# Preparing the next head pair inside the scan of the current one, in a recurrent mixing stage

## What was changed

The preparation becomes a class whose steps can be placed one by one. The first pair is still prepared in a block of its own, with the same eight banks. The steps of pairs 1 to 3 are placed between the jobs of the scan of the pair before. There they share two PSUM banks in turn; the other six form three regions of two banks, which all jobs of both directions use in turn, and TensorE waits until the job three places earlier has been taken out. The preparation's temporaries live in slots 2 to 4 of the weight ring, so 14 of the 16 modulation panels use slots 0 and 1 alone. R, the bonus and two temporaries of a pair lie in the buffers of the pair before; the small carries have two buffers. In the out block the first panel is multiplied before the squares' sums, and the rounding of a later weight panel on ScalarE comes after the panels.

```diff
@@ -117,18 +117,18 @@
+    def add(self, *pieces, split=True, row=PW, n_slot=SLOTS):
+        self.place(pieces, (pieces[0][0].shape[0] // P, row, sum(src.shape[1] for src, _ in pieces)), split, n_slot)
...
+class RwkvPrep:
+    def __init__(self, nc, g, hp, f, low, par, restart, temps, banks):
+        nm = f"rw{hp}_"
+        self.nc, self.g, self.hp, self.f, self.low, self.par, self.restart = nc, g, hp, f, low, par, restart
+        self.banks = banks
+        self.shared = banks[1] is banks[0]
+        self.low_done = g.sem(nm + "decay_logits")
...
+        temp = lambda i: temps[:, i * TA:(i + 1) * TA]
+        self.kk, self.ic, self.cs = temp(0), temp(1), temp(2)
+        self.sg = (temp(3), temp(4))
+        self.ex = ((temp(5), temp(6), temp(7)), (temp(3), temp(2), temp(4)))
+        self.sq = temp(6)
+        self.col = lambda name, i=hp: g.cols[:, g.col[name] + i:g.col[name] + i + 1]
+        self.hc = slice(hp * P, (hp + 1) * P)
+        self.lat, self.ctx = slice(TC, TA), slice(0, TC)
+    def decay(self, pe, d):
+        e = slice(64 * d, 64 * (d + 1))
+        x, y = self.banks[d]
+        if d and self.shared:
+            pe.wait_ge(self.sig_done, d)
+        w = self.par.w2[e, self.hc]
+        self.nc.tensor.matmul(x[:], w, self.low.wl[e, self.lat], start=True, stop=True)
+        self.nc.tensor.matmul(y[:, 0:TC], w, self.low.wl[e, self.ctx], start=True, stop=True).then_inc(self.low_done, 1)
...
+    def head_sums(self, pe):
+        x, y = self.banks[3]
+        if self.shared:
+            pe.wait_ge(self.sig_done, 3)
+        pe.wait_ge(self.sq_ready, 1)
+        self.nc.tensor.matmul(x[:], self.g.headsum[:], self.sq[:, self.lat], start=True, stop=True)
+        self.nc.tensor.matmul(y[:, 0:TC], self.g.headsum[:], self.sq[:, self.ctx], start=True, stop=True).then_inc(self.sums_done, 1)
+    def bonus_sums(self, pe):
+        pe.wait_ge(self.sig_done, 3)
+        pe.wait_ge(self.bounded, 1)
+        pe.wait_ge(self.bonus_in, 1)
+        self.nc.tensor.matmul(self.banks[0][0][:], self.g.headsum[:], self.f.terms, start=True, stop=True).then_inc(self.sums_done, 1)
...
+    def root(self, act):
+        act.wait_ge(self.bounded, 1)
+        self.nc.scalar.activation(self.sq, self.sq, ACT.Ln).then_inc(self.logged, 1)
+        act.wait_ge(self.logged, 1)
+        self.nc.scalar.activation(self.sq, self.sq, ACT.Exp, scale=-0.5).then_inc(self.root_done, 1)
+    def exps(self, act, d):
+        f, (e0, e1, e2) = self.f, self.ex[d]
+        end, mid = (CH - 1, CH // 2 - 1) if d == 0 else (0, CH // 2)
+        b3 = self.cs.rearrange("c (b t) -> c b t", t=CH)
+        act.wait_ge(self.exps_in, d + 1)
+        self.nc.scalar.activation(f.pc[:, d, :].unsqueeze(2), b3[:, :, end:end + 1], ACT.Exp, scale=-DECAY)
+        self.nc.scalar.activation(f.pm[:, d, :].unsqueeze(2), b3[:, :, mid:mid + 1], ACT.Exp, scale=-DECAY)
+        self.nc.scalar.activation(f.pn[:, d, :].unsqueeze(2), b3[:, :, mid:mid + 1], ACT.Exp, scale=DECAY).then_inc(self.exps_out, 1)
+        if d == 0:
+            act.wait_ge(self.keys_normed, 1)
+        act.wait_ge(self.exps_out, 4 * d + 1)
+        self.nc.scalar.activation(e1, e0, ACT.Exp, scale=DECAY).then_inc(self.exps_out, 1)
+        self.nc.scalar.activation(e2, e2, ACT.Exp, scale=-DECAY).then_inc(self.exps_out, 1)
+        act.wait_ge(self.exps_out, 4 * d + 2)
+        self.nc.scalar.activation(e0, e0, ACT.Exp, scale=-DECAY).then_inc(self.exps_out, 1)
...
+    def accumulate(self, dve, d):
+        V, sg, (e0, e1, e2) = self.nc.vector, self.sg[d], self.ex[d]
+        blocks = lambda x: x.rearrange("c (b t) -> c b t", t=CH)
+        o = slice(None, None, 1 if d == 0 else -1)
+        mid = CH // 2 - 1 if d == 0 else CH // 2
+        dve.wait_ge(self.sig_done, d + 1)
+        if d:
+            dve.wait_ge(self.exps_out, 1)
+        self.step.link(dve, V.tensor_tensor_scan(self.cs[:, o], self.restart[:], sg[:, o], 0.0, ALU.mult, ALU.add))
+        b3 = blocks(self.cs)
+        self.step.link(dve, V.tensor_tensor(blocks(e0), b3, b3[:, :, mid:mid + 1].to_broadcast([P, TA // CH, CH]), ALU.subtract))
+        V.tensor_tensor(e2, e0, sg, ALU.subtract).then_inc(self.exps_in, 1)
+    def keys(self, dve):
+        V, f = self.nc.vector, self.f
+        dve.wait_ge(self.sig_done, 3)
+        self.step.link(dve, V.tensor_scalar(f.less, self.ic, 1.0, self.col("k_a"), ALU.subtract, ALU.mult))
+        self.step.link(dve, V.scalar_tensor_tensor(f.k, f.less, 1.0, f.k, ALU.add, ALU.mult))
+        V.scalar_tensor_tensor(f.terms, f.r, self.col("r_k"), f.k[:, self.lat], ALU.mult, ALU.mult).then_inc(self.bonus_in, 1)
+    def norm_keys(self, dve):
+        V = self.nc.vector
+        dve.wait_ge(self.root_done, 1)
+        V.tensor_tensor(self.kk, self.kk, self.sq, ALU.mult).then_inc(self.keys_normed, 1)
+        dve.wait_ge(self.keys_normed, 1)
+        V.scalar_tensor_tensor(self.ic, self.kk, -1.0, self.ic, ALU.mult, ALU.mult).then_inc(self.keys_ready, 1)
...
+    def scale_rows(self, dve, d):
+        V, f, (e0, e1, e2) = self.nc.vector, self.f, self.ex[d]
+        dve.wait_ge(self.keys_ready, 1)
+        dve.wait_ge(self.exps_out, 4 * d + 2)
+        self.step.mark(V.tensor_tensor(f.Bh[:, d], self.ic, e1, ALU.mult))
+        dve.wait_ge(self.exps_out, 4 * d + 4)
+        self.step.mark(V.tensor_tensor(f.R[:, d], f.r, e0[:, self.lat], ALU.mult))
...
+def rwkv_prepare(nc, g, f, low, par, restart, temps):
+        acc = [tmp.enter_context(nc.psum_tensor(f"rw0_p{i}", [P, T], F32)) for i in range(8)]
+        prep = RwkvPrep(nc, g, 0, f, low, par, restart, temps, [acc[2 * i:2 * i + 2] for i in range(4)])
...
+def rwkv_scan(nc, g, hp, f, tri, prep_of):
@@ -1265,14 +1356,16 @@
         E = [E0, E1]
-        bank = [[[tmp.enter_context(nc.psum_tensor(f"{nm}q{d}{r}{b}", [P, T], F32)) for b in range(2)] for r in range(2)] for d in range(2)]
-        region = {"SB": 0, "SK": 1, "SR": 0, "KT": 1, "M0": 0, "BT": 1, "AKV": 1, "T1": 0, "M1": 1, "N1": 0, "T2": 1, "M2": 0, "N2": 1,
-                  "T3": 0, "M3": 1, "N3": 0, "T4": 1, "AT": 0, "N4": 1, "XA": 0, "XV": 1, "ZA": 0, "ZV": 1, "YA": 0, "YV": 1,
-                  "G": 0, "H": 1, "RP": 0, "Y": 0}
+        bank = [[tmp.enter_context(nc.psum_tensor(f"{nm}q{r}{b}", [P, T], F32)) for b in range(2)] for r in range(3)]
+        prep_banks = [tmp.enter_context(nc.psum_tensor(f"{nm}p{b}", [P, T], F32)) for b in range(2)]
+        prep = prep_of([prep_banks] * 4) if prep_of else None
+        turns = [("SB", 0), ("SK", 0), ("SB", 1), ("SK", 1), ("SR", 0), ("KT", 0), ("SR", 1), ("KT", 1), ("V", 0)]
+        turns += [(job, d) for job in pe_jobs[4:] for d in range(2)]
+        region = {turn: i % 3 for i, turn in enumerate(turns)}
         head = lambda h: slice(HD * h, HD * (h + 1))
         chunk = lambda s: slice(CH * s, CH * (s + 1))
-        part = lambda d, name, b, n=NB // 2: bank[d][region[name]][b][:, 0:n * CH].rearrange("p (s t) -> p s t", t=CH)
-        cell = lambda d, name, h, i, n: bank[d][region[name]][i // n][head(h), (i % n) * CH:(i % n + 1) * CH]
+        part = lambda d, name, b, n=NB // 2: bank[region[name, d]][b][:, 0:n * CH].rearrange("p (s t) -> p s t", t=CH)
+        cell = lambda d, name, h, i, n: bank[region[name, d]][i // n][head(h), (i % n) * CH:(i % n + 1) * CH]
         eye = lambda h: g.ident[head(h), head(h)]
@@ -1303,7 +1396,20 @@
+            def bank_free(name, d):
+                i = turns.index((name, d)) - 3
+                if i < 0:
+                    return
+                name, d = turns[i]
+                if name == "V":
+                    pe.wait_ge(v_turned, 1)
+                elif name in act_jobs:
+                    act(d, name)
+                else:
+                    dve(d, name)
             def run(name, d):
+                bank_free(name, d)
                 if name == "SB":
@@ -1397,7 +1503,7 @@
                     for h in range(2):
-                        last = mm(bank[d][1][h][head(h), 0:HD], GT[d][head(h), s], S[d][head(h), s], start=True, stop=True)
+                        last = mm(bank[region[name, d]][h][head(h), 0:HD], GT[d][head(h), s], S[d][head(h), s], start=True, stop=True)
                 elif name == "Y":
@@ -1411,14 +1517,24 @@
                 run("SK", d)
+            if prep:
+                prep.decay(pe, 0)
             for d in range(2):
...
                 run("KT", d)
-            dve(0, "SR")
+            bank_free("V", 0)
             for h, s in both_heads(NB // 2):
-                last = mm(cell(0, "SR", h, s, NB // 2), f.v[head(h), chunk(s)], eye(h), start=True, stop=True)
+                last = mm(cell(0, "V", h, s, NB // 2), f.v[head(h), chunk(s)], eye(h), start=True, stop=True)
             last.then_inc(v_placed, 1)
             for job in pe_jobs[4:]:
+                if prep and job == "BT":
+                    prep.decay(pe, 1)
+                elif prep and job == "AKV":
+                    prep.gate(pe)
+                elif prep and job == "T1":
```

(183 more changed lines are left out.)

19 lines of the change are left out of this document (6 added, 13 removed).

## The computation

```python
def rwkv_prepare(u, w0, w2, a0, a2, g2, k_k, k_a, r_k):
    r, k, v, wl_f, wl_b, al, gl_f, gl_b = split_cols(u, RWKV_SPLITS)
    def decay(wl, w0_d, w2_d):
        w_log = -jax.nn.softplus(-(w0_d + jnp.tanh(wl) @ w2_d)) - 0.5
        return heads(jnp.exp(-jnp.exp(w_log)))
    iclr = jax.nn.sigmoid(a0 + al @ a2)
    kk = heads(k * k_k)
    kk = kk / jnp.maximum(jnp.linalg.norm(kk, axis=-1, keepdims=True), 1e-12)
    k_mod = heads(k * (1.0 + (iclr - 1.0) * k_a))
    bonus = (jnp.sum(r * k_mod * r_k, axis=-1, keepdims=True) * v).reshape(B, T, -1)
    ...
def rwkv7_scan(r, w, k, v, a, b, s0):
    def step(S, inp):
        r_t, w_t, k_t, v_t, a_t, b_t = inp
        sa = jnp.einsum('bhvk,bhk->bhv', S, a_t)
        S = S * w_t[:, :, None, :] + sa[..., None] * b_t[:, :, None, :] + v_t[..., None] * k_t[:, :, None, :]
        return S, jnp.einsum('bhvk,bhk->bhv', S, r_t)
```

## The kernel as it stood

| what | value |
|---|---|
| time, median of 3 runs | 3268.77 us (3268.39 to 3279.97) |
| the profiled execution's own time | 3283.76 us |
| its span in the profile | 3281.9 us |
| mean granted clock of TensorE | 0.938 |
| TensorE busy | 2906.7 us, 89% |
| VectorE busy | 1175.2 us, 36% |
| ScalarE busy | 907.1 us, 28% |
| GpSimd busy | 782.2 us, 24% |
| the recurrent part, first preparation to last out block | about 409 to 1060 us |

### One profiled run, no edit

How to read it: one execution, slowest core, us unless ns; L and a number is a source line. 1 busy time by engine, 2 the same in 40 slices (tenths; PEclk the granted TensorE clock), 3 DMA queues, 4 the chain that set the end, 5 groups by cost and what they waited for, 6 DMA issues and landing times. The chain is left out here.

```text
span 3281.9 us, 54673 instructions
## 1 busy us (share of the span) xinstructions
PE 2906.7 (89%) x24557; PEld 2258.3 (69%) x24557; DVE 1175.2 (36%) x1726; ACT 907.1 (28%) x1522; POOL 782.2 (24%) x218
## 2 busy tenths in 40 slices
PE   6978878787877798898989999997899999899998
PEld 4755767677676553233359998896788877678887
DVE  2343454545444420010156467645211113421111
ACT  3132032222322311000034534544322222232221
POOL 3321230303031100000023223221344433334443
PEclk8988988888888889999999999998899999999999
DMA  6111201010102269999932221122123322223231
GB/s 242 61 45 43 84 3 55 3 55 3 55 3 86 77 249 427 426 427 427 422 125 69 78 78 65 54 76 77 65 93 99 98 88 85 77 77 98 95 103 52
DMA packets 171628, 397.58 MB, mean 121 GB/s; under 512 B 9551, under 2 KB 99636, under 8 KB 146036
## 3 DMA queue, kind: packets, MB, share of 16 engines
q1 hardware_dynamic: 170416, 390.70, 32.5%
q10 hardware_dynamic: 980, 3.40, 0.3%
HBM read 387.71 MB, written 4.19 MB: 119 GB/s over the span
## 5 line engine op out<-in xcount | busy, mean ns | idle before, releaser
L179 POOL TENSOR_TENSOR weight_ring_lo<-weight_ring,weight_hi 128x2048 fp32r<-128x2048 f32 (+1 forms) x144 | 661.2, 4592 | 1999.4 <-ACT weight_hi L168 1959.6
L168 ACT CAST weight_hi<-weight_ring 128x2048 fp32r<-128x2048 f32 (+1 forms) x144 | 271.2, 1885 | 681.6 <-PE mlp_o L213 246.5
L213 PE MATMUL a_o<-weight_hi,latT_hi 128*128 128x512 f32 x576 | 178.2, 432 | 2.5 <-PEq L3002 2.5
L213 PE MATMUL a_o<-weight_ring_lo,latT_hi 128*128 128x512 f32 x576 | 159.6, 400 | 0.0
L213 PE MATMUL a_o<-weight_hi,latT_lo 128*128 128x512 f32 x576 | 157.9, 396 | 0.0
L213 PE MATMUL mlp_o<-weight_hi,mlp_hid_hi 128*128 128x512 f32 x512 | 138.8, 393 | 9.8 <-issue 9.8
L213 PEld LDWEIGHTS a_o<-weight_hi,latT_hi 128*128 128x128 f32 x576 | 133.3, 273 | 17.5 <-issue 8.7
L2878 DVE TENSOR_TENSOR x<-x,mlp_o 128x512 f32<-128x512 f32 x64 | 44.0, 688 | 280.6 <-PE mlp_o L213 280.6
L213 PEld LDWEIGHTS a_o<-weight_ring_lo,latT_hi 128*128 128x128 f32 x576 | 134.8, 270 | 8.9
L213 PEld LDWEIGHTS a_o<-weight_hi,latT_lo 128*128 128x128 f32 x576 | 134.4, 270 | 8.1
L2863 DVE TENSOR_TENSOR mlp_hid<-mlp_hid,mlp_h 128x512 f32<-128x512 f32 x64 | 41.2, 685 | 271.7 <-ACT mlp_hid L2838 271.7
(11 more groups left out here) (567 smaller groups left out, 5843.5 us busy)
## 6 DMA issues: line engine op xcount, KB each, us to landing
weight_ring<-in_mlp_w SPq DMA_DIRECT2D x64, 1024.0 KB, 5.1
weight_ring<-in_a_wqkv SPq DMA_DIRECT2D x36, 1024.0 KB, 5.1
weight_ring<-in_w_up SPq DMA_DIRECT2D x32, 1024.0 KB, 20.7
weight_ring<-in_w_gate SPq DMA_DIRECT2D x31, 1024.0 KB, 21.6
weight_ring<-in_w_down SPq DMA_DIRECT2D x31, 1024.0 KB, 20.8
weight_ring<-in_w_mod SPq DMA_DIRECT2D x24, 1024.0 KB, 7.8
weight_hi_spare<-in_w_up SPq DMA_DIRECT2D x12, 1024.0 KB, 20.1
weight_hi_spare<-in_w_gate SPq DMA_DIRECT2D x12, 1024.0 KB, 22.5
```

The source lines that it names most:

```text
L168: self.nc.scalar.copy(self.view(self.hi[:, q % 2], p, True), self.view(self.slots[self.slot[p]], p, True)).then_inc(self.hi_ready, 1)
L179: self.nc.gpsimd.tensor_tensor(self.view(self.lo[:, s], p, True), self.view(self.slots[s], p, True), self.view(self.hi[:, q % 2], p, True) ...
L213: last = nc.tensor.matmul(dst, left(a, HK * r + k), right(b, k), start=(r + a + b + k == 0), stop=(r == 1 and a == 1 and k == HK - 1))
```

## On the chip

Faster: a run takes 1.4% less time than it did.

| | before | after |
|---|---|---|
| time, median | 3270.91 us | 3224.78 us (3221.83 to 3229.45) |
| ratio, 95% interval | | 0.9859 (0.9843 to 0.9876) |
| profiled execution: time, span | 3283.76, 3281.9 us | 3229.45, 3227.7 us |
| mean granted clock | 0.938 | 0.949 |

The account below looks back on a forecast made before the run. TensorE was taken to bound the scan, and a VectorE, ScalarE and GpSimd chain the exposed preparation. Per pair 32 + 1.2 - 4.7 - 1.5 - 1 = 26 us, 78 us for three: 3190 us, range 3168 to 3220.

Parts of the forecast that it names:

- out blocks: Out stage: only two of four panels are loaded ahead, the rest land behind it; 1 us allowed for each pair.
- preparations of pairs 1 to 3 off the path: Ahead of each scan: three of four preparations, exposed in full, leave the path, each worth 32 us.
- late drains: In the scan: 1.5 us allowed for each pair for the three regions being taken out late.
- VectorE's and ScalarE's share: In the scan: most of VectorE's 23.5 us of preparation fits gaps where it waits for TensorE, longest shown 11.7 us.
- The matmuls: In the scan: the preparation's nine matmuls add some 4.7 us to TensorE's bound, priced by the shortest durations.
- The clock: At the scan's opening: following a busy stretch avoids the slow clock and saves some 1.2 us more.
- The named way to a slower kernel: In-order VectorE and ScalarE hold back drains, each scan grows over 33 us, about 3290 us; chance of slower 0.04.

Follow-up runs that it names:

- the second profile of the changed kernel: The changed kernel, unchanged, profiled again on one chip beside the kernel before: span 3222.7 us, ratio 0.984 (0.9824 to 0.9857).
- the second profile of the kernel before: The kernel before, unchanged, profiled once more on one chip beside the changed kernel: span 3270.4 us.

## Looking back

### Why the prediction was right in direction and too high in size

The kernel is faster by 1.4% because three of four preparations, in which TensorE mostly waited, left the path: with two of the three put back into blocks of their own it took 3267.8 us against 3264.7 us of the kernel before. The gain is 46 us (51 on a second chip) and not 78: of the 93 us of preparation that left the path 45 come back, 23 of them in the scans, 15 in the out blocks between the scans and 7 behind. The largest miss is in the out blocks, which keep only two of their four weight panels loaded ahead: they got longer by 15 us where 3 were forecast. The next is in the scans, 23 us where 15 were forecast, as the preparation's matmuls cost TensorE more there than was counted.

The sum, from two profiled executions on one chip that are 47.7 us apart (rows rounded):

| term | predicted, us | traced, us |
|---|---|---|
| preparations of pairs 1 to 3 off the path | -3 x 32 = -96 | -93.0 |
| out blocks of pairs 0 to 2, from the first matmul to that of the next block | +3 x 1 = +3 | +15.1 |
| scans of pairs 0 to 2 (4.7 of matmuls, 1.5 of late drains, less 1.2 of clock) | +3 x 5 = +15 | +23.3 |
| scan of pair 3 | 0 | +3.4 |
| last out block to the projection | 0 | +4.3 |
| all else | 0 | -0.9 |
| sum | -78 | -47.7 |

- The exposed preparation was read rightly. It took 29 to 33 us a pair, with TensorE idle for most of it, and it is gone: in the changed kernel the scans of pairs 1 and 2 begin 1.5 to 1.6 us behind the out block's last matmul.
- That VectorE's and ScalarE's share fits into the scan was right. Where VectorE had a gap of 11.7 us it still waits 3.3 us for TensorE. The 1.5 us allowed for late drains did not show: in the scans of pairs 0 to 2 TensorE is idle for 20.2 us in all before and 20.8 after, while its busy time grows by 22.7. Three PSUM regions instead of four cost nothing that shows: scans without a preparation took 109.3 to 112.0 us with three and 108.2 to 111.1 us with four. So pair 3's 3.4 us lie within the spread of such scans and are left unexplained.
- The matmuls were mis-sized: 4.7 us counted, 7.0 us traced (four steps of about 1.48 us and one of about 1.06 us). The prediction priced a 512-column matmul by one record, 0.59 us, and each float32 matmul leaves two records one behind the other; the row's count, 16 for 8 matmuls, said so. It accounts for nearly all of the 7 to 8 us by which a scan with a preparation is longer: with all nine matmuls issued twice, 6.0 us more of them in a scan, the three scans grew by another 5.0 to 6.4 us, while pair 3's scan, which has none, did not grow.
- The clock gave nothing back that counts. The prediction took it that an opening behind a busy stretch runs at the full clock and saves 1.2 us. The first four groups of pair 1's scan take 7.30 us before and 7.29 after, and pair 2's 7.07 after. The out block's end is no busy stretch: the windows around the start of pair 2's scan in the changed kernel (the scan's first matmul is at 714.45 us, 1.5 us behind the out block's last work) show TensorE busy for 1.68 of the 4.40 us ahead, and then the lower of the two clock levels, 0.50 of 2.4 GHz, over the scan's first 2.85 us:

```profile
core 0: us, PE busy (x) PEld busy (x) DVE busy (x) ACT busy (x) POOL busy (x), PEclk, DMA share, GB/s
710.00:714.40 4.40, 1.68 (x32) 1.15 (x26) 1.97 (x4) 1.15 (x2) 0.00 (x0) 0.95 0.90 296
714.45:717.30 2.85, 2.85 (x54) 2.85 (x56) 0.00 (x0) 1.24 (x1) 0.00 (x0) 0.50 0.46 165
717.30:720.30 3.00, 3.00 (x106) 3.00 (x104) 1.08 (x3) 0.00 (x0) 1.81 (x1) 0.98 0.02 5
```

- The step that failed most was the out block: 1 us was allowed for each, and the three got longer by about 2, 3 and 10 us, 12 more than allowed. Panels 2 and 3 start to load only when panels 0 and 1 are used, and TensorE waits 1.4 and 1.8 us for them. Ahead of pair 3 the block is longer still: SyncE has seven loads to issue there where it had four, each of the first four as a slot comes free and the last three behind them. The queue's timeline there and TensorE's next scan matmul, from the second profile of the changed kernel, and then the queue's in the second profile of the kernel before, where the next block's first matmul is at 880.13 us:

```profile
839.65 13.39 SPq L156 DMA_DIRECT2D weight_ring<-in_w_mod  x6
853.08 2.95 SPq L156 DMA_DIRECT2D weight_ring<-in_w_out  x1
...
857.09 2.82 PE L1415 MATMUL rws_q<-rw_A,rw_Bh 64*64 64x64 f32 x48 [5.03 <-PEq L3159]
```

```profile
870.97 3.86 SPq L156 DMA_DIRECT2D weight_ring<-in_w_mod  x3
876.21 1.75 SPq L156 DMA_DIRECT2D weight_ring<-in_w_out  x1
```

  In all six traces with the change the scan of pair 3 begins 1.05 to 1.15 us behind the last of these seven issues. No run changes their number, so that they end this block is read from the traces and not shown by a run.

- The last out block was not in the sum at all. The change moves ScalarE's rounding of a weight panel behind the modulation panels, and with it one of the two subtractions that GpSimd makes from rounded weight panels. Before, the first of them ran at the block's start; now both run at its end. From GpSimd's timeline before (two rows; the block's first matmul is at 1032.46 us), and from VectorE's and GpSimd's after (the block's first matmul is at 968.68 us):

```profile
1034.46 4.52 POOL L179 TENSOR_TENSOR weight_ring_lo<-weight_ring,weight_hi 128x2048 fp32r<-128x2048 f32 x1 [65.75 <-ACT weight_hi L168]
1048.66 4.50 POOL L179 TENSOR_TENSOR weight_ring_lo<-weight_ring,weight_hi 128x2048 fp32r<-128x2048 f32 x1 [9.68 <-ACT weight_hi L168]
```

```profile
985.03 4.52 DVE L1769 TENSOR_TENSOR latT<-rwo_yc 128x512 f32<-128x512 f32 x1
989.85 3.95 DVE L1780 TENSOR_TENSOR post_gains<-mod,cols 128x8 f32<-128x8 f32 x1
...
984.00 9.78 POOL L179 TENSOR_TENSOR weight_ring_lo<-weight_ring,weight_hi 128x2048 fp32r<-128x2048 f32 x2 [79.26 <-ACT weight_hi L168]
```

  GpSimd ends 25.1 us behind the block's first matmul instead of 20.7, and the projection's first matmul follows 4.2 us later in both: that is the 4.3 us. VectorE's two operations, which took 1.06 and 0.17 us before, are held beside GpSimd, the second until 993.80 us where GpSimd ends at 993.78 us. The Trainium skill, "SBUF — State Buffer", section "SBUF: two separate sides", states that VectorE operations with two inputs in SBUF and GpSimd share a port pair that one of them holds for its whole instruction; the trace agrees. The holding itself costs little here, as VectorE ends with GpSimd and the two subtractions take 9.8 us instead of 9.0.
- Most of both losses of the out blocks comes back together: with the old order there, and panels 2 and 3 in two slots that the preparation has left by then, loaded from the block's start, the kernel took 0.980 of before (0.9777 to 0.9822) against 0.9859. From an out block's first matmul to the next scan's it then takes 16.8, 16.7 and 21.7 us in place of 20.1, 20.0 and 26.9. With the old order alone it took 0.9861: 4.4 us came back in the last block, and the waits for the panels took it away in the others.

The named way to a slower kernel, drains held back by steps that are not ready, was not seen: TensorE's idle time in the scans stayed as it was.

### What to carry to other kernels

Work moved into a stretch that another engine bounds cost that engine's share of it in full here and the rest almost nothing, so size that one share from records times their count, not from one record. When buffers are given to the moved work, follow whose prefetch used them: here leaving that prefetch two of five slots cost the largest part of the missing gain, and loads placed in the slots again as soon as they were free, with the old order of the out block, brought 0.4 to 0.6% back. The loads that are issued at the end of a block, and work moved to its end on an engine that finishes last, belong in the sum too.

### What the runs showed of the hardware

- A scan that follows the out block with 1.5 us of idle time between opens on the lower clock level all the same: 0.95 was granted over the 4.4 us ahead, in which TensorE was busy for 1.68 us, then 0.50 over 2.85 us of dense matmuls, and 0.98 after that. That opening's 48 records took 2.83 us where later ones take 1.58.
- A VectorE operation on 128x8 with both inputs in SBUF took 3.95 us instead of 0.17 us beside a GpSimd operation on 128x2048; two of the same size just ahead of it, with an input in PSUM, took 0.17 and 0.16 us beside the same operation, as before.
- Each float32 matmul here leaves two records one behind the other: a 512-column one has a shortest record of 0.59 us, and its two together cover 1.12 us.
